# The shared PSUM banks split into two rings of two, with a new order of four engines' programs in the DeltaNet loop

### What is the reference?

```python
def chunked_gated_delta_rule(q, k, v, g, beta):      # chunks of 64, per head
    ...
    g = jnp.cumsum(g.reshape(b, h, n, c), axis=-1)
    decay = jnp.where(incl, jnp.exp(jnp.where(incl, diff, 0.0)), 0.0)
    a_mat = jnp.where(strict, jnp.einsum('bhnid,bhnjd->bhnij', kb, k) * decay, 0.0)
    u = lax.linalg.triangular_solve(ia, vb, ...)
    w = lax.linalg.triangular_solve(ia, kb * jnp.exp(g)[..., None], ...)
    ...
    def step(s, xs):
        q_c, k_c, u_c, w_c, qk_c, sd_c = xs
        v_new = u_c - jnp.einsum('bhck,bhkv->bhcv', w_c, s)
        o_c = jnp.einsum('bhck,bhkv->bhcv', q_c, s) + jnp.einsum('bhij,bhjv->bhiv', qk_c, v_new)
        s = s * sd_c[..., None, None] + jnp.einsum('bhck,bhcv->bhkv', k_c, v_new)
        return s, o_c

def gated_deltanet_mixer(h, w_in, conv_w, a_log, dt_bias, norm_w, w_out):
    proj = h @ w_in
    ...                                              # split: qkv, z, b_logit, a_logit
    qkv = jax.nn.silu(causal_depthwise_conv(qkv, conv_w))      # width 4
    ...                                              # l2-normed q, k; beta; g
    o = chunked_gated_delta_rule(to_bht(q), to_bht(k), to_bht(v), to_bht(g), to_bht(beta))
    gate = jax.nn.silu(z.reshape(bsz, t, GDN_V_HEADS, GDN_HEAD_V).astype(jnp.float32))
    o = rms_norm(o, norm_w) * gate
    return o.reshape(bsz, t, GDN_V).astype(h.dtype) @ w_out

def reference(...):
    for i in range(DEPTH):                           # 2 layers
        h = rms_norm(x, pre_norm_w[i])
        y = gated_deltanet_mixer(h, ...) if i % 2 == 0 else short_conv_mixer(h, ...)
        x = x + rms_norm(y, post_norm_w[i])
```

### What does the change do?

`take` keeps two counters in place of one: projection units (`c` and `z`) turn through banks 0 and 1, all other uses (`css`, `row`, `kk`, `e`, `g`, `tr`, `ks`, `yt`) through banks 2 and 5. The lists of TensorE, ScalarE, VectorE and GpSimd for one turn of the loop are put in a new order; the operations in them are the same. `x0` gets a wait more. Part of the diff, with ScalarE's list in full as it is after:

```diff
-        turns = [0]
+        turns = {"units": 0, "short": 0}
+        BANKS = {"units": (0, 1), "short": (2, 5)}

         def take(e, key):
-            x = turns[0]
-            turns[0] += 1
-            b, pos = POOLED[x % len(POOLED)], x // len(POOLED)
+            pool = "units" if key[0] in ("c", "z") else "short"
+            x = turns[pool]
+            turns[pool] += 1
+            b, pos = BANKS[pool][x % 2], x // 2
...
             def x0(n):
+                if n > 0:
+                    e.wait_ge(S("x_up"), 6 * n)
                 e.wait_ge(S("ueven"), n + 1)
```

More of the change, by code:

```diff
@@ L431, in pe_program @@
                 w0, w1, w2, w3 = s, s - 1, s - 2, s - 3
-                if 1 <= w1 < NW:
-                    c_half(8 * w1 + 7, 0)
-                    c_half(8 * w1 + 7, 1)
                 if 0 <= w2 < NW:
+                    x_lv(2 * w2 + 1, 3)
                     q_lv(2 * w2 + 1, 3)
-                    x_lv(2 * w2 + 1, 3)
-                    vv(2 * w2, 1)
+                    ks(2 * w2, 1)
+                if 1 <= w0 < NW:
+                    c_half(8 * w0, 0)
+                    c_half(8 * w0, 1)
+                if 0 <= w2 < NW:
+                    m_lv(2 * w2 + 1, 4)
                 if 0 <= w1 < NW:
@@ L441, in pe_program @@
                 if 0 <= w2 < NW:
-                    ktr(2 * w2 + 1, 0)
-                    m_lv(2 * w2 + 1, 4)
+                    gg(2 * w2 + 1, 1)
+                    vv(2 * w2, 1)
+                    x_lv(2 * w2 + 1, 4)
+                    q_lv(2 * w2 + 1, 4)
                 if 0 <= w1 < NW:
@@ L447, in pe_program @@
                     s_prod(2 * w2, 1)
-                    gg(2 * w2 + 1, 1)
+                    ktr(2 * w2 + 1, 1)
+                    m_lv(2 * w2 + 1, 5)
+                    o_prod(2 * w2, 1)
                 if 0 <= w1 < NW:
                     ee(2 * w1, 0, 1)
+                if 0 <= w2 < NW:
+                    x_lv(2 * w2 + 1, 5)
+                if 0 <= w1 < NW:
                     kk(2 * w1, 0)
                 if 0 <= w2 < NW:
-                    x_lv(2 * w2 + 1, 4)
-                    q_lv(2 * w2 + 1, 4)
+                    q_lv(2 * w2 + 1, 5)
                 if 0 <= w1 < NW:
@@ L515, in pe_program @@
                 if 0 <= w1 < NW:
-                    ktr(2 * w1, 0)
+                    q_lv(2 * w1, 1)
+                    x_lv(2 * w1, 1)
+                if 0 <= w2 < NW:
+                    s_prod(2 * w2 + 1, 0)
+                if 0 <= w1 < NW:
+                    ee(2 * w1 + 1, 0, 1)
+                if 0 <= w2 < NW:
+                    o_prod(2 * w2 + 1, 0)
+                if 0 <= w1 < NW:
+                    kk(2 * w1 + 1, 0)
+                    m_lv(2 * w1, 2)
+                    z_half(2 * w1, 0, 0)
+                    z_half(2 * w1, 0, 1)
+                    x_lv(2 * w1, 2)
+                    q_lv(2 * w1, 2)
+                if 0 <= w2 < NW:
+                    ytr(2 * w2, 1)
+                    ks(2 * w2 + 1, 1)
+                if 0 <= w1 < NW:
+                    m_lv(2 * w1, 3)
+                    gg(2 * w1, 0)
+                if 0 <= w2 < NW:
+                    vv(2 * w2 + 1, 1)
+                if 0 <= w1 < NW:
+                    ee(2 * w1 + 1, 1, 0)
+                    x_lv(2 * w1, 3)
                     q_lv(2 * w1, 3)
-                    x_lv(2 * w1, 3)
+                    ee(2 * w1 + 1, 1, 1)
                 if 0 <= w2 < NW:
@@ L531, in pe_program @@
                     kk(2 * w1 + 1, 1)
+                    ktr(2 * w1, 0)
                     q_lv(2 * w1, 4)
                     x_lv(2 * w1, 4)
+                    z_half(2 * w1, 1, 0)
+                    z_half(2 * w1, 1, 1)
+                    m_lv(2 * w1, 5)
                 if 1 <= w0 < NW:
-                    c_half(8 * w0 + 4, 0)
-                    c_half(8 * w0 + 4, 1)
+                    c_half(8 * w0 + 3, 0)
+                    c_half(8 * w0 + 3, 1)
                 if 0 <= w1 < NW:
-                    m_lv(2 * w1, 5)
-                    z_half(2 * w1, 0, 0)
-                    z_half(2 * w1, 0, 1)
+                    ks(2 * w1, 0)
                     x_lv(2 * w1, 5)
@@ L556, in pe_program @@
                 if 1 <= w0 < NW:
+                    css_one(w0, 0)
                     c_half(8 * w0 + 5, 0)
@@ L583, in pe_program @@
                 if 0 <= w1 < NW:
-                    ks(2 * w1, 1)
+                    m_lv(2 * w1 + 1, 2)
+                if 1 <= w0 < NW:
+                    css_one(w0, 2)
+                if 0 <= w1 < NW:
+                    s_prod(2 * w1, 0)
+                if 1 <= w0 < NW:
+                    css_one(w0, 3)
+                if 0 <= w1 < NW:
+                    x_lv(2 * w1 + 1, 2)
+                    q_lv(2 * w1 + 1, 2)
+                    ktr(2 * w1 + 1, 0)
+                    o_prod(2 * w1, 0)
                 if 0 <= w2 < NW:
@@ L588, in pe_program @@
                     m_lv(2 * w1 + 1, 3)
+                if 1 <= w0 < NW:
+                    c_half(8 * w0 + 7, 0)
+                    c_half(8 * w0 + 7, 1)
             phase_end(e, 1)
@@ L825, in act_program @@
                 w0, w1, w2, w3 = s, s - 1, s - 2, s - 3
+                if 0 <= w2 < NW:
+                    vscale(2 * w2 + 1, 0)
+                    scopy(2 * w2, 0)
+                    osquare(2 * w2, 0)
                 if 1 <= w1 < NW:
                     tap3(8 * w1 + 7)
+                if 0 <= w2 < NW:
+                    x_up(2 * w2 + 1, 3)
                 if 0 <= w3 < NW:
                     ycopy(2 * w3 + 1, 1)
-                if 0 <= w2 < NW:
-                    x_up(2 * w2 + 1, 3)
-                    vcopy(2 * w2, 1)
+                if 1 <= w0 < NW:
+                    tap3(8 * w0)
                 if 0 <= w1 < NW:
@@ L835, in act_program @@
                 if 0 <= w2 < NW:
-                    ktv_copy(2 * w2 + 1, 0)
-                    vscale(2 * w2 + 1, 0)
+                    gexp(2 * w2 + 1, 1)
+                    vcopy(2 * w2, 1)
+                    x_up(2 * w2 + 1, 4)
                 if 0 <= w1 < NW:
@@ L840, in act_program @@
                 if 0 <= w2 < NW:
-                    gexp(2 * w2 + 1, 1)
+                    ktv_copy(2 * w2 + 1, 1)
+                    vscale(2 * w2 + 1, 1)
                 if 0 <= w1 < NW:
@@ L844, in act_program @@
                 if 0 <= w2 < NW:
-                    x_up(2 * w2 + 1, 4)
+                    x_up(2 * w2 + 1, 5)
+                    osquare(2 * w2, 1)
                 if 0 <= w1 < NW:
@@ L854, in act_program @@
                 if 0 <= w2 < NW:
-                    x_up(2 * w2 + 1, 5)
-                    scopy(2 * w2, 1)
-                    vscale(2 * w2 + 1, 1)
                     zsilu(2 * w2 + 1, 0)
-                if 1 <= w0 < NW:
-                    tap3(8 * w0)
                 if 1 <= w1 < NW:
                     silu(8 * w1 + 5)
+                    silu(8 * w1 + 6)
+                if 0 <= w2 < NW:
+                    zsilu(2 * w2 + 1, 1)
+                if 1 <= w1 < NW:
+                    silu(8 * w1 + 7)
+                if 1 <= w0 < NW:
+                    tap3(8 * w0 + 1)
                 if 0 <= w1 < NW:
                     x_up(2 * w1, 0)
[L865 to L888, removed]
                 if 1 <= w0 < NW:
@@ L891, in act_program @@
                 if 0 <= w2 < NW:
-                    ycopy(2 * w2, 1)
+                    vcopy(2 * w2 + 1, 0)
+                    ycopy(2 * w2, 0)
+                if 0 <= w1 < NW:
+                    eexp(2 * w1 + 1, 0, 0)
+                    x_up(2 * w1, 1)
+                    eexp(2 * w1 + 1, 0, 1)
                 if 1 <= w0 < NW:
                     tap3(8 * w0 + 2)
+                if 0 <= w2 < NW:
+                    scopy(2 * w2 + 1, 0)
+                    osquare(2 * w2 + 1, 0)
+                if 0 <= w1 < NW:
+                    x_up(2 * w1, 2)
+                if 0 <= w2 < NW:
+                    ycopy(2 * w2, 1)
+                if 0 <= w1 < NW:
+                    gexp(2 * w1, 0)
+                if 0 <= w2 < NW:
+                    vcopy(2 * w2 + 1, 1)
+                if 0 <= w1 < NW:
+                    eexp(2 * w1 + 1, 1, 0)
+                    x_up(2 * w1, 3)
+                    eexp(2 * w1 + 1, 1, 1)
+                    gexp(2 * w1, 1)
+                if 1 <= w0 < NW:
                     silu(8 * w0 + 1)
                 if 0 <= w1 < NW:
+                    zsilu(2 * w1, 0)
+                    x_up(2 * w1, 4)
+                if 0 <= w2 < NW:
+                    scopy(2 * w2 + 1, 1)
+                if 0 <= w1 < NW:
                     ktv_copy(2 * w1, 0)
-                    x_up(2 * w1, 3)
                     vscale(2 * w1, 0)
+                    zsilu(2 * w1, 1)
                 if 1 <= w0 < NW:
@@ L929, in act_program @@
                     x_up(2 * w1 + 1, 1)
-                    gexp(2 * w1, 1)
+                if 1 <= w0 < NW:
+                    silu(8 * w0 + 4)
+                if 0 <= w1 < NW:
```

(115 more changed lines are left out.)

164 lines of the change are left out of this document (38 added, 126 removed).

### Where does the old version spend its time?

The page is one execution under the profiler, slowest core; times in us unless marked ns, Lnnn a source line. Parts: engine busy times, 40 slices in busy tenths (PEclk is TensorE's granted clock), DMA queues, the critical chain, the costliest instruction groups (busy, mean ns, idle before and its releaser), DMA issues.

```text
span 1710.1 us, 43162 instructions; the slowest of 8 cores (1693.4 to 1710.1 us)
## 1 busy us (share of the span) xinstructions
PE 1510.4 (88%) x13198; PEld 851.8 (50%) x13372; DVE 1048.6 (61%) x1657; ACT 1004.7 (59%) x2352; POOL 950.5 (56%) x1697
## 2 busy tenths in 40 slices
PE   1658899889999898899997779999999999999997
PEld 1335565556656555565555534444444444444443
DVE  1647888888888888798887525553334443344221
ACT  3657899899999899899998724341111111111211
POOL 5657777787777877687777522223433333333233
PEclk9879999999999999999998878889999999999998
DMA  9233100100000102100006154344442221211242
GB/s 203 85 50 51 20 10 3 27 2 3 2 3 2 27 3 33 21 2 3 2 3 84 19 127 124 111 125 95 79 70 40 35 50 25 50 25 26 86 151 108
DMA packets 33533, 84.74 MB, mean 50 GB/s; under 512 B 3872, under 2 KB 4128, under 8 KB 33312
## 3 DMA queue, kind: packets, MB, share of 16 engines
q0 software_dynamic: 20496, 37.82, 14.1%
q1 hardware_dynamic: 12816, 44.15, 7.9%
HBM read 103.00 MB, written 16.78 MB: 70 GB/s over the span
## 4 chain that ended last, share of the span: by engine, by line
PE 54%; ACT 16%; issue 12%; POOL 7%; DVE 6%; DMA 2%; POOLq 1%; ACTq 1%; SPq 0%; DVEq 0%
PE psum L219 53%; ACT L654 3%; ACT ex L654 3%; DVE cacc L996 3%; ACT X L654 2%; ACT oj L654 2%; PE psum L220 2%; DMA AQ<-x 1%; DMA wn<-pre_norm_w 1%; ACT cacc L654 1%; ACT bv L654 1%; POOL qd L1456 1%; ACT vn L654 1%; ACT yT L654 1%; POOL rk L1390 1%
## 5 line engine op out<-in xcount | busy, mean ns | idle before, releaser
L996 DVE SCALAR_TENSOR_TENSOR cacc<-psum,gcw,cacc 128x512 f32<-128x512 f32 x384 | 283.9, 746 | 36.7 <-ACT cacc L654 25.9
L219 PE MATMUL psum<-yT,scwa 128*128 128x512 bf16 x1003 | 225.3, 384 | 2.9 <-ACT yT L963 1.8
L219 PE MATMUL psum<-yT,gw 128*128 128x512 bf16 x1004 | 221.3, 379 | 1.1
L654 ACT ACTIVATE scrB<-psum 128x512 f32<-128x512 f32 x64 | 38.2, 597 | 290.6 <-PE psum L219 290.6
L219 PE MATMUL psum<-hT,yT 128*128 128x512 bf16 x724 | 189.0, 405 | 8.0 <-ACT ex L654 3.0
L996 DVE SCALAR_TENSOR_TENSOR U<-psum,E_l,U 128x512 bf16<-128x512 f32 x192 | 143.2, 746 | 36.2 <-PE psum L219 34.9
L219 PEld LDWEIGHTS psum<-yT,scwa 128*128 128x128 bf16 x1024 | 101.0, 99 | 125.2 <-issue 15.1
L997 DVE TENSOR_TENSOR sc_cu<-psum,scrA 128x512 f32<-128x512 f32 x64 | 44.3, 692 | 191.3 <-PE psum L219 188.3
L219 PEld LDWEIGHTS psum<-yT,gw 128*128 128x128 bf16 x1024 | 100.3, 98 | 120.7
L997 DVE TENSOR_TENSOR Mb<-psum,mask 128x512 bf16<-128x512 f32 x192 | 131.8, 687 | 34.8 <-PE psum L219 34.1
L996 DVE SCALAR_TENSOR_TENSOR sc_t<-sc_cu,sc_cw,sc_t 128x512 f32<-128x512 f32 x128 | 96.2, 751 | 72.6 <-POOL sc_t L1659 66.0
(11 more groups left out here) (167 smaller groups left out, 3544.7 us busy)
## 6 DMA issues: line engine op xcount, KB each, us to landing
xs<-x SPq DMA_DIRECT2D x16, 512.0 KB, 4.5
scwa<-w_sc POOLq DMA_DIRECT2D x32, 256.0 KB, 6.7
mid<-xs SPq DMA_DIRECT2D x16, 512.0 KB, 5.3
xs<-mid SPq DMA_DIRECT2D x16, 512.0 KB, 3.3
gw<-w_sc POOLq DMA_DIRECT2D x32, 256.0 KB, 6.9
out<-xs SPq DMA_DIRECT2D x16, 512.0 KB, 2.7
AQ<-x SPq DMA_DIRECT2D x8, 512.0 KB, 6.5
yT<-x SPq DMA_DIRECT2D x8, 512.0 KB, 8.0
```

The source lines that it names most:

```text
L219: mm = lambda out, l, r, start=True, stop=True: e.matmul(out, lhsT=l, rhs=r, start=start, stop=stop)
L654: act = lambda out, i, f, **kw: e.activation(out=out, in_=i, func=f, **kw)
L996: stt = lambda o, a, s, b, op0, op1: e.scalar_tensor_tensor(out=o, in0=a, scalar=s, in1=b, op0=op0, op1=op1)
```

### What were the times without the change?

| what | value |
|---|---|
| time before, median of 3 runs | 1710.53 us (1708.63 to 1710.6) |
| time of the profiled execution | 1711.89 us |
| its span on the slowest core | 1710.1 us |
| PE / DVE / ACT / POOL busy in the span | 1510.4 / 1048.6 / 1004.7 / 950.5 us |
| PE / DVE / ACT / POOL busy in 200 to 900 us | about 90 / 86 / 93 / 76% |
| table loads on ACT in the whole span | 101, 1283 ns each |
| table loads on ACT in 100 to 950 us | 92, 118.0 us in all |
| mean granted TensorE clock of the slowest core | 0.957 of full speed |

### What happened to the run time?

Run time went up by 0.61%.

The changed kernel took 1719.13 us (median) against 1710.53 us before; the ratio is 1.0061, with a 95% interval of 1.0044 to 1.0077. Disturbed runs are left out of all ratios here, and a time of a kernel is worked out from its ratio where its own median holds such runs.

The account below looks back on a forecast made before the run. ScalarE, busy 94.0 us of 100, plus waits between interlocked lists was taken to set the turn. About 40 us of loads and 23 us of waits made 63; half reaching the end, 32 us less, gave 1678 us (1652 to 1706).

Parts of the forecast that it names:

- Two table loads a turn, 40 us on the fullest engine, half of it at the end: DeltaNet loop, ScalarE: list changes fall from six to four a turn, saving 2.56 us, about 40 us over 16 turns.
- turn of 54.7 us: Loop turn length taken from one table load to its counterpart, read as ScalarE's work plus waits between interlocked lists.
- Half of the 46.6 us of waits, 23 us: Loop waits for X on GpSimd (17.8 us), spl (15.7) and qd (13.1): half counted as possible to save, 23 us.
- TensorE's own work is a floor that a turn can't come near: Loop: TensorE's 49.7 us of a 54.7 us turn doesn't shrink; serial levels and recurrence keep a turn well above it.
- The split of the banks gives nothing by itself; its risk is stops of 3 us on every turn: Loop: about 30 short uses share two banks; stops might cost 3 us a turn beyond savings; slower by over 0.2%: 0.12.
- The time named for this risk: Whole kernel at about 1725 us if bank stops cost 3 us a turn more than the loads give back.
- The phases behind the loop stay as they are: Phases after the loop were expected to stay unchanged; no size was given.

### Why was the prediction wrong?

**The outcome and its cause.** The prediction was 1678 us and faster; the kernel took 1719.1 us where the old one took 1710.5. The saved table loads did not make the steady turn of the loop shorter (a steady turn is one of turns 6 to 9 of 16, which issue no weight loads): it took 53.6 us after and 53.1 before. And two losses outside the steady turn came on top; these two are the main cause of the slowdown. The first is ahead of the loop, where two PSUM banks for the projection units stop TensorE: with the nine bank uses there dealt over four banks again, the changed kernel took 6.8 us less. The second is in the turns in which GpSimd issues weights at the head of its list: with the issues moved behind its first operations of the turn it took 14 us less (1704.8 us). With both it took about 1700 us. The kernel before took 1701.3 us in its executions without a low TensorE clock behind the loop, so the two together account for the whole loss of about 18 us at an equal clock, within a few us of noise.

**"Two table loads a turn, 40 us on the fullest engine, half of it at the end": this step failed.** The loads went, 31 of 92 between 100 and 950 us. But ScalarE's fullness, 94 us of 100, was taken for its being on the path. The old kernel with all six loads of a turn taken away had 7.3 us less ScalarE work in a turn, and its steady turn shrank by 0.4 us, from 53.1 to 52.7. Two loads were worth about 0.15 us a turn there, not 1.3. The turn of 54.7 us that the sum started from wasn't typical either; it issued gate weights for a part of its length.

**The loads aren't worthless at every place.** With two loads put back into the changed kernel the steady turn rose from 53.6 to 55.6 us and the whole to 1751 us. So with six loads the new lists are 2.5 us a turn behind the old ones with six, if the place where they were put back is typical, and the two saved loads pay most of that. With no loads at all both kernels take 52.5 to 52.7 us. Which of the moved operations makes the new lists so sensitive was not tried.

**"Half of the 46.6 us of waits, 23 us": this step failed.** The waits did shrink as it said: those of TensorE for X on GpSimd and of ScalarE for the state are gone, that for the split rows fell from 15.7 to 5.5 us, that for qd from 13.1 to 9.2 us. The turn didn't follow. TensorE's waits for the operands of the inverse levels rose, for U from 11.2 to 21.2 us and for Mb from 11.3 to 16.0 us.

**"TensorE's own work is a floor that a turn can't come near": right as far as it went.** TensorE's work was about 48.5 us of a turn of 53.5 before and after. What fills the other five is no single engine: 16 projection matmuls left out in a turn, 2.4 us of its busy time, gave 0.7 us; 2.9 us off VectorE gave 0.2 us when it came off the masks of the inverse levels and 0.4 us when it came off the convolution taps; four table loads off ScalarE, 5.0 us of its busy time, gave 1.1 us. For the masks the trace shows where the time went: VectorE's waits for TensorE in front of the next operation on U grew from 43.0 to 73.4 us. These runs show that none of the edits alone frees the turn; which chain is the longest is open.

**"The split of the banks gives nothing by itself; its risk is stops of 3 us on every turn": wrong in place.** In the loop, TensorE's waits for the readers of the projection banks stayed small: between 100 and 950 us those for VectorE's taps were 2.2 us in all (11.0 before) and those for the SiLU of the gates 4.4. The stops came ahead of the loop, which the prediction did not look at: banks are dealt there too, for eight projection units, and with two banks for them TensorE waited 7.6 us for VectorE's taps, and the input transposes behind each unit with it. The loop began 7.5 us later on the slowest core. The time named for this risk was also mis-summed: 3 us on each of 16 turns are 48 us and give about 1758 us, not 1725. No run has the old dealing of the banks in the loop under the new lists, or the two rings under the old lists, so what the rings and the orders do to the steady turn apart from each other isn't known.

**What the prediction left out: the DMA issues in GpSimd's list.** At the head of three turns GpSimd issues four gate-weight loads, 2.26 us. Right behind them the new order puts qd (the queries times their decay, grow), the rms scale of the outputs and kd. ScalarE can't write the next grow before qd has read the old one, vn stands behind grow in ScalarE's list, and TensorE's recurrence needs vn. The old order has the rms scale ahead of the issues and grow later. In the turn looked at, the fifth, TensorE stopped for 1.83 and 1.17 us and its granted clock fell to 0.50 (1.2 GHz) between the two stops, for 6 us and more. The three turns took 57.2, 58.4 and 58.6 us, with a low clock in each, where the old kernel took 55.2, 54.5 and 55.4 at a clock of 1.00, and 53.5 to 53.8 with the issues moved. The old kernel with its issues moved wasn't run, so the part of its own 55 us that is such a loss isn't known.

**"The phases behind the loop stay as they are": the work did, the clock didn't.** In the profile before, the slowest core had a granted clock of 0.81 through the first output projection, and took 122.0 us for the code that took 111.9 us after. That hid half of the loss. The executions of the kernel before in which some cores have the low clock took 1710.7 us and those in which none has it 1701.3, and the changed kernel took 1719.1 with none. So the measured 0.6% is about 1% at an equal clock. The change is slower by either measure.

### What carries over to other kernels?

An engine that is busy 94% isn't thereby the limit. Where four engines are interlocked at 75 to 94%, take work off each in turn and look at the length of a steady turn: here 2.4 to 7.3 us off one engine gave 0.2 to 1.1 us. When a loop is reordered, look at the turns that differ from the steady one (DMA issues, filling) and at every other caller of a shared allocator: the loss that could be given back lay there, 7 and 14 us. Issue DMAs from GpSimd where its next results aren't awaited; two stops of TensorE, 3.0 us together, came with a fall of its clock between them here, and the turn took 4.6 us more than with the issues moved. And before a difference of 1% is put down to a change, compare cores and executions with the same granted clock in the phases that the change doesn't touch.

### What did the runs show of the hardware that I had not expected?

- One ScalarE table load (1283 ns in the mean in every run) was worth 0.07 us of a steady turn (old lists, all six taken away), 0.3 us (new lists, all four taken away) or 1.0 us (new lists, two put back).
- In the profile before, a granted clock of 0.81 lasted 162 us on cores 2, 3, 6 and 7, and the other two cores of each die kept their clock in the same phase. None of the profiles of the changed kernel or of the experiments shows it. By the mean clocks of the cores it came in 41 of 48 executions of the kernel before, on one, two or three pairs of neighbouring cores. The Trainium skill, "TensorE: Matmul & The Clock Gate", section "Seeing it yourself", describes a limiter that takes the whole die to 13/16, 0.81, when three of its cores run dense matmuls. The value agrees with the 0.81 measured; that it takes the whole die does not, since here two cores of each die had it, and the measurement decides.
